# All twenty column blocks of the input projection ahead of the mLSTM chunks

**Trace summary.** The page is one execution under the profiler, slowest core; times in us unless marked ns, Lnnn a source line. Parts: engine busy times, 40 slices in busy tenths (PEclk is TensorE's granted clock), DMA queues, the critical chain, the costliest instruction groups (busy, mean ns, idle before and its releaser), DMA issues.

```text
span 1107.5 us, 15831 instructions
## 1 busy us (share of the span) xinstructions
PE 948.7 (86%) x5716; PEld 578.0 (52%) x5716; DVE 425.5 (38%) x945; ACT 182.8 (17%) x353; POOL 347.6 (31%) x613
## 2 busy tenths in 40 slices
PE   3999979899897878888687479999989999777776
PEld 2788869645554434444344456444456555444342
DVE  5301144767752223132227873003365322221216
ACT  5311021222210000000016421102351000000003
POOL 1278900184247666656641000000011122011100
PEclk9999989999799999899999879999998999999999
DMA  7126850650669999999983773904036999999965
GB/s 253 39 77 227 305 227 1 253 181 20 230 252 402 424 422 427 398 395 393 402 341 145 81 87 101 425 21 168 23 132 262 419 425 423 423 426 423 424 278 207
DMA packets 53600, 292.39 MB, mean 264 GB/s; under 512 B 11633, under 2 KB 22001, under 8 KB 34071
## 3 DMA queue, kind: packets, MB, share of 16 engines
q1 hardware_dynamic: 41607, 270.29, 62.9%
q0 software_dynamic: 8640, 16.03, 3.9%
q10 hardware_dynamic: 3296, 5.31, 1.7%
HBM read 270.47 MB, written 36.80 MB: 277 GB/s over the span
## 4 chain that ended last, share of the span: by engine, by line
PE 55%; DMA 29%; DVE 7%; SPq 4%; issue 3%; POOL 1%; ACT 1%; POOLq 0%; DVEq 0%; ACTq 0%
DMA arena<-in_w_gu 18%; PE ps L733 13%; PE ps L857 10%; PE ps L1001 9%; PE ps L1196 5%; DMA arena<-in_w_down 4%; PE ps L991 3%; SPq L564 2%; DMA arena<-scratch_hd,idx_now 2%; PE ps L928 2%; PE ps L887 2%; DVE arena L1592 1%; DMA arena<-scratch_kp 1%; PE ps L1153 1%; PE ps L1149 1%
## 5 line engine op out<-in xcount | busy, mean ns | idle before, releaser
L1001 PE MATMUL ps<-arena 128*64 128x256 f32 x2048 | 239.0, 389 | 57.6 <-DMA arena<-in_w_gu 57.6
L1001 PEld LDWEIGHTS ps<-arena 128*64 128x64 f32 x2048 | 147.8, 140 | 149.5 <-DMA arena<-in_w_gu 55.2
L2343 POOL TENSOR_TENSOR arena<-arena 128x256 f32<-128x256 f32 (+3 forms) x192 | 132.6, 690 | 41.7 <-POOL arena L2343 41.4
L2244 POOL TENSOR_TENSOR arena<-arena 128x32 f32<-128x32 f32 (+5 forms) x202 | 93.5, 463 | 159.7 <-DMA arena<-in_s_d 79.2
L733 PE MATMUL ps<-arena 128*128 128x260 f32 x640 | 142.0, 383 | 0.0
L991 PE MATMUL ps<-arena 128*64 128x512 f32 x512 | 120.5, 613 | 13.4 <-DMA arena<-in_w_down 12.8
L733 PEld LDWEIGHTS ps<-arena 128*128 128x128 f32 x640 | 121.4, 191 | 18.8 <-issue 0.4
L857 PE MATMUL ps<-arena 128*128 128x512 f32 x256 | 115.8, 603 | 3.9 <-DVE arena L1756 3.7
L1975 DVE TENSOR_TENSOR arena<-arena,ps 128x128 f32<-128x128 f32 x64 | 18.4, 288 | 261.1 <-ACT arena L1446 261.1
L1446 ACT ACTIVATE arena<-ps 128x128 f32<-128x128 f32 x64 | 17.8, 278 | 470.3 <-PE ps L1001 470.3
L1592 DVE TENSOR_TENSOR arena<-arena 128x32 f32<-128x32 f32 (+18 forms) x125 | 70.7, 565 | 35.6 <-DMA arena<-scratch_rows 21.7
(11 more groups left out here) (225 smaller groups left out, 980.9 us busy)
## 6 DMA issues: line engine op xcount, KB each, us to landing
arena<-in_w_gu SPq DMA_DIRECT2D x64, 2048.0 KB, 13.3
arena<-in_w_down SPq DMA_DIRECT2D x64, 1024.0 KB, 14.0
arena<-in_w_in SPq DMA_DIRECT2D x10, 1024.0 KB, 6.0
scratch_yd<-arena SPq DMA_DIRECT2D x2, 4160.0 KB, 18.6
arena<-scratch_yd SPq DMA_DIRECT2D x16, 512.0 KB, 7.4
arena<-in_w_out SPq DMA_DIRECT2D x1, 4096.0 KB, 12.2
scratch_hd<-arena ACTq DMA_DIRECT2D x8, 512.0 KB
arena<-in_w_glu SPq DMA_DIRECT2D x2, 2048.0 KB, 7.8
```

The lines of the kernel that those rows point to most:

```text
L1001: mm = pe.matmul(ps[CAP * f:CAP * f + CAP, 2 + s, 0:256], XT[l][:, kc, CAP * s:CAP * s + CAP], WGU[l][i][s][:, kc, 256 * f:256 * f + 256], ...
L2244: step(g_.tensor_tensor(out, a, b, op))
L2343: g_.tensor_tensor(o, x, y, f).then_inc(sem("matrix_steps"), 1)
```

**Old kernel.**

| what | value |
|---|---|
| median of 3 runs | 1107.02 us (1106.66 to 1113.74) |
| profiled execution, its own time | 1109.26 us |
| its span in the trace | 1107.5 us |
| mean granted TensorE clock | 0.954 |
| TensorE busy | 948.7 us (86%) |
| VectorE busy | 425.5 us (38%) |
| ScalarE busy | 182.8 us (17%) |
| projection matmuls, line 733 | 142.0 us busy, 640 instructions, idle before them 0.0 us |

**Computes.**

```
z = h @ w_in_ab            # 1024 -> 512 pool + 4 x 512 (q, k, v, o) + 8 gates
# mLSTM, 4 heads of 128, chunks of 128 tokens, carry (c, n, m):
dmat    = where(causal, bcum[l] - bcum[s] + li[s], -inf)
w_intra = exp(dmat - m_row);  w_inter = exp(inter - m_row)
s   = (q @ k.T) * w_intra
num = s @ v + w_inter * (c @ q)
den = sum(s) + w_inter * (n . q)
h   = num / max(|den|, exp(-m_row))
c, n = decay * c + (v * wg).T @ k,  decay * n + wg . k
ml_out = h * sigmoid(o)
mix = concat(pool_out, ml_out) @ w_out_ab
```

**Modification.** Blocks 16 to 19 are computed right after block 15, ahead of the transposes of the sample rows. The order of the PSUM jobs follows. ScalarE empties blocks 14 and 15 one after the other, before its exponentials of the mLSTM weights, and blocks 16 to 19 behind them as before.

```
 jobs_of_kernel:
-    j += [(("z", n), "act") for n in range(10, 16)]
+    j += [(("z", n), "act") for n in range(10, 20)]
     j += [(("st",), "dve")]
     for c in range(TILES):
         j += [(("kt", c), "dve"), (("s", c), "dve")]
-        if c:
-            j += [(("z", 15 + c), "act")]
         j += [(("kv", c), "dve")]
-    j += [(("num", 0), "dve"), (("z", 19), "act"), (("num", 1), "dve"), (("num", 2), "dve")]
+    j += [(("num", 0), "dve"), (("num", 1), "dve"), (("num", 2), "dve")]
 TensorE:
-            for n in range(10, 16):
+            for n in range(10, 20):
                 project(n)
             ring.wait_emptied(pe, "z", 15)
             ring.wait_free(pe, "st")
@@ in the chunk loop, after the scores
-                if c:
-                    project(15 + c)
                 ring.wait_emptied(pe, "kt", c)
@@
             numerator(0)
-            project(19)
             numerator(1)
             numerator(2)
 ScalarE:
             a.activation(SM, SM, ACT.Exp).then_inc(sem("gate_exps"), 1)
+            z_out(14, Zv[:, 2])
+            z_out(15, Zv[:, 3])
             for h in range(H):
-                if h % 2 == 0:
-                    z_out(14 + h // 2, Zv[:, 2 + h // 2])
                 act.wait_ge(sem("w_in_exp"), h + 1)
```

**Effect.** Run time went up by 0.8%.

| | before | after |
|---|---|---|
| median | 1107.67 us (4 runs) | 1116.95 us (4 runs) |
| ratio of after to before | | 1.008, 95% interval 1.0053 to 1.0107 |
| profiled execution, its own time | 1109.26 us | 1116.47 us |
| its span | 1107.5 us | 1114.6 us |
| mean granted TensorE clock | 0.954 | 0.949 |

The kernel is 9.3 us slower, 0.8%. The changed kernel was timed a second time later on, with 1116.67 us against 1108.36 us: 8.3 us slower.

A forecast was written before the change was run, and what follows sets the result against it. The prediction took TensorE to set the pace up to block 15, and VectorE to set it in the chunks after the change. VectorE's uncovered work, 7 us, and TensorE's slow clock, 3 us, gave 1117 us, between 1111 and 1123.

The forecast's parts named there:

- VectorE's work laid bare: Chunks and numerators: without projection blocks as cover, numerator 3 comes at 215.3 against 208.29, 7 us later.
- the clock: TensorE, little over half busy for 40 us after the move, runs more matmuls slowly: 3 us as an estimate.
- the idle time is moved and not filled: The 5.39 us TensorE idle time after block 15 comes later, since the sample transposes move behind the four blocks.
- The pace of a chunk: Each chunk after the first k·v product goes at VectorE's pace, 4.94 us, so the fourth starts at 199.5.
- the sum: Block 19 ends at 177.1, first k·v product 184.7, fourth 199.5, its state update 202.2, numerator 3 at 215.3.
- the first k·v product: After block 19 ends at 177.1, transposes and VectorE's sample work bring this product to 184.7.
- one reading: In the kernel before, a projection block stands in every chunk and hides VectorE's work.
- The numerators: From the fourth state update to numerator 3: 16.0 us before, less 2.9 waiting for block 19, leaves 13.1.
- the delay goes through to the end: Output projection, router and expert loads hang on the last numerator, so its 7 us delay reaches the end.
- The way to a faster kernel: Blocks 16 to 19 fill 5.4 us idle, VectorE stays covered, clock fast: 1100 us; over 1% faster given 0.03.

**Why the prediction was right.**

The forecast was 1117 us, from the kernel before at 1107.02 us: 7 us for VectorE's work laid bare and 3 us for the clock. The measured time is 1116.95 us against 1107.67 us, and 1116.67 us against 1108.36 us when it was timed again.

**Main cause.** The four projection blocks between mLSTM chunks and numerators hid VectorE's work. Moved ahead of the chunks, they leave the path there to VectorE. The stretch from ScalarE's start on block 15 to the first matmul of the output projection takes 76.0 us instead of 66.3 us. With unused matmuls added in TensorE's waits of the changed kernel, so that the clock was full in the chunks, the stretch takes 72.87 us, 6.5 us over the 66.33 us of the kernel before. The other 3.2 us (3.8 us in a second pair of profiles) are the slow clock.

**That the idle time is moved and not filled** was right. TensorE waited 5.39 us for VectorE after block 15, and waits 4.50 us after block 19. The transposes of the sample rows stand behind the last block, and VectorE's work on them, 176.04 to 179.96 us, can only start then. But this is not where the time is lost. With these transposes left behind block 15 and the four blocks after them, the idle time is filled, and the stretch still took 73.3 us, 7.0 us more than before; the kernel took 1114.55 us.

**The pace of a chunk**, 4.94 us from VectorE's rows, was right where the clock is full: 4.85, 5.11 and 5.09 us in the kernel with the added matmuls. In the changed kernel the chunks were 6.20, 5.10 and 5.45 us apart, as matmuls that VectorE waits for were slow. So the sum came out where it was made for: from the end of block 19 to VectorE's last numerator the forecast without the clock was 38.2 us (177.1 to 215.3), the kernel with the added matmuls took 38.1 us (175.56 to 213.61) and the changed kernel 41.3 us (175.13 to 216.38). A smaller term missed: the first k·v product was put 7.6 us after block 19 and came after 7.1 us. The sample transposes were ready sooner, as they no longer wait for ScalarE to empty the block just ahead of them (0.76 us in the kernel before). And one reading was too broad: a block stood in three of the four chunks, not in every one. The sum does not use it.

**The numerators** were to win back 2.9 us of waiting for block 19, and did: numerator 0 to 2 follow each other on VectorE without a wait. With only that place emptied and three blocks left between the chunks, the kernel took 1112.49 us, the stretch 2.5 us more than before. With only the places between the chunks emptied, it took 1115.08 us, the stretch 5.3 us more, of which 4 had been expected: that kernel too ran into the slow clock, in its fourth chunk.

**The clock** was an estimate of 3 us, and the stretch shows 3.2 to 3.8 us. That it would cost something was read from a row, but the size had no sum behind it, so that it met the measured one so closely is in part luck. The clock fell to half (1.2 GHz) after waits: the granted clock was 0.54 over the 6 us behind the idle time in the kernel before. The first k·v product, four matmuls that the trace shows as eight instructions, took 2.09 us in the changed kernel and 1.16 us with the added matmuls in front of it, and the last pooling product took 2.07 us instead of 1.15 us. The Trainium skill, page "TensorE: Matmul & The Clock Gate", section "What's actually happening", says that "the default state is throttled, and activity releases the throttle". The trace agrees: the same product at the same place took 2.09 us after 4.50 us without work, and 1.16 us with work in that wait.

**That the delay goes through to the end** was right as far as it can be shown. From the first matmul of the output projection to that of the first expert layer it is 98.5 to 99.2 us in all eight profiles taken of these kernels, whatever came before. The first expert layer, whose length from there to the S5 layer's gated projection goes from 373.7 to 380.9 us among these profiles, is where single microseconds can no longer be followed. The kernel with the added matmuls shows it: 3 us sooner at the output projection, but 1117.22 us in all beside 1116.67 us for the changed kernel. So the 3 us of the clock are shown up to the first expert matmul and not in the time of the whole kernel.

**The way to a faster kernel**, 1100 us, asked for blocks that fill the idle time with VectorE still covered. Each of the four blocks already hides a piece of VectorE's work, so one that fills the idle time leaves such a piece bare. Whether moving a single block pays was not run: the block between the numerators is worth 2.5 us of the stretch at its place, and the idle time was 5.39 us.

**What to carry to other kernels.**

Before work of one engine is moved to an earlier gap, look at what the other engines do under it at its old place; and see whether the gap is really filled or only waits for something that now starts later. Here independent matmuls were worth most where VectorE was busy, a block for each piece of its work. Rounds in which TensorE waits a little each time can cost twice, as the matmuls that the other engine waits for slow down as well: 3.2 of the 9.7 us here, up to the output projection.

**What the runs showed of the hardware.**

TensorE's clock also fell where no single wait was long. With the sample transposes ahead of the last four blocks, the waits in front of the k·v products were 1.51, 1.92, 2.18 and 2.17 us, with 2.9 us of matmuls between them, and the fourth product took 2.09 us instead of 1.16 us. In the changed kernel, eight unused matmuls in the first wait (3.62 us of work) and three in each further one (1.46 us) were enough to keep the granted clock at 1.00 through the chunks, where it was 0.76 without them.

Where the clock falls is not fixed by the kernel. In one profile of the changed kernel the third k·v product took 1.34 us and the fourth 1.16 us; in the other the third took 1.16 us and the fourth 2.09 us.
